# The last two units of the last down projection in halves of the tokens

## Chip, cores and metric

One core of a Trainium2 chip. The metric is the device time of one execution in microseconds, the median of several runs. Engines: TensorE (PE), VectorE (DVE), ScalarE (ACT), GpSimd (POOL), and the sync engine (SP), which issues most DMAs.

## The reference

Three transformer-like blocks over one sequence of 512 tokens with a model width of 1024, in float32. What bears on this case is the very end: the last feed-forward layer and the final norm.

```python
def _rmsnorm(x, gain):
    xf = x.astype(jnp.float32)
    y = xf * lax.rsqrt(jnp.mean(xf * xf, axis=-1, keepdims=True) + RMS_EPS)
    return (y * gain.astype(jnp.float32)).astype(x.dtype)

    for i in range(DEPTH_2):
        ...
        h = _rmsnorm(x, norm_ffn[i])
        x = x + jnp.square(jax.nn.relu(h @ ffn_w1[i])) @ ffn_w2[i]
    return _rmsnorm(x, norm_final)
```

`ffn_w1` is 1024 x 4096 and `ffn_w2` 4096 x 1024. The mean is over the 1024 channels of one token, so the final norm of a token needs all its channels, and of no other token anything.

## The kernel before

**Layout.** Activations lie transposed: the 1024 channels are eight tiles of 128 partitions (KT = 8), and the 512 tokens (S) run along the free axis. X (the residual), Y, AH, AL, HH, HL are [128, 8, 512] tensors in SBUF. PSUM is used as eight banks B[0] to B[7] of 128 x 512 float32, each a bank by itself.

**Matmuls.** Each float32 product is made of three with float32r operands: high part of the weights by high part of the activations, high by low, low by high (lines 337, 338, 339). A *unit* is one output tile of 128 channels for all 512 tokens: 8 x 3 matmuls of 128 x 128 weights and 512 moving columns into one bank. Weights come as a stream of 292 units (NQ = 73 groups of four slots): SP loads a slot of RAW, GpSimd splits it into WH and WL (lines 263 and 268), TensorE uses it. At the end of the kernel the stream has run dry: GpSimd's last split is long done when the last units run.

**Feed-forward.** `mlp` on TensorE (line 677) runs four chunks of the hidden layer. A chunk is eight up-projection units, whose results ScalarE and VectorE turn into HH and HL, and eight down-projection units that use these and alternate between banks 4 and 5 (line 704). A down unit j >= 2 first waits on `yread`, by which VectorE says that it has read the bank two units back. VectorE adds each unit's bank into Y (lines 1738 and, in the last chunk, 1750). In the last chunk of the last layer VectorE also does the following for each tile j (lines 1748 to 1762): multiply Y by RB, the scale of the norm ahead of the layer (1752; the product is linear and relu squared is homogeneous, so that scale is applied behind it), add to X (1758), and add the square of the tile before into SUM (`square_sum`, lines 1433 to 1442; the first four squares at once, after that one by one at 1442). ScalarE squares X into Y (line 1408).

**End.** TensorE multiplies SUM by a matrix of ones into bank 7 (line 990), which puts each token's sum over all channels on every partition. It is a float32 product, not float32r. ScalarE makes the final scale from it in RB with Ln and Exp (`rsqrt`, lines 1003 and 1005). VectorE multiplies each of the eight X tiles by the gain and RB into Y (line 1998, a scalar_tensor_tensor), and SP stores each finished tile of 128 x 512 to `out` (line 238), a run of 2 KB for each partition.

**Order.** All orders are written out by hand. Each engine runs its own list strictly in order, and semaphores tie the lists together: `unit_done` counts units, `fin_xsq` squares, `fin_sum` sums, `fin_stat`, `fin_rb`, `fin_out` the steps of the end.

Of the kernel before, what the change touches and what calls it, by code (L numbers as in the profile page):

```python
# [20 lines left out]
D = 1024  # L21
# [28 lines left out]
UW = S + PAD  # L50
NQ = 73
FFN_CHUNKS = 4

def each(stages, kind, n):
    return [(f"{p}_{kind}", n) for p in stages]
# [98 lines left out]
def build(nc, xT, memT, wstream, vecs, w_f, w_gk, gk_up, pool_w, bands, ident_d, masks_bf, gla_masks, out):  # L154
    ctx = ExitStack()
    with ctx:
# [5 lines left out]
        def sem(name):  # L162

            name = SHARED[name][0] if name in SHARED else name
            if name not in sems:
                sems[name] = ctx.enter_context(nc.semaphore(name))
            return sems[name]

        def nth(name, n):

            return n + SHARED[name][1] if name in SHARED else n
# [54 lines left out]
        @block.sync  # L226
        def _(sp):
            for u in range(4):
                sp.dma_start(RAW[:, u, :], wstream[0, u // 2, u % 2]).then_inc(sem(f"raw_first{u}"), 16)
                sp.dma_start(X[:, 2 * u:2 * u + 2, :], xT[:, 2 * u:2 * u + 2, :]).then_inc(sem(f"x_in{u}"), 16)  # L230
            with sp.Fori(1, NQ) as i:
                for s in range(4):

                    sp.wait_ge(sem(f"raw_split{s}"), nth(f"raw_split{s}", i))
                    sp.dma_start(RAW[:, s, :], wstream[i, s // 2, s % 2]).then_inc(sem(f"raw_in{s}"), 16)
            for t in range(KT):
                sp.wait_ge(sem("fin_out"), nth("fin_out", t + 1))
                sp.dma_start(out[:, t, :], Y[:, t, :]).then_inc(sem("stored"), 16)
            sp.wait_ge(sem("stored"), nth("stored", 16 * KT))


# [83 lines left out]
        def _(pe):  # L325
# [348 lines left out]
            post_stat("o2")  # L674


            def mlp(p, name, before=None, up=UP0, xbanks=(0, 1, 2, 3, 4, 5)):
                def bank_read(j):
                    pe.wait_ge(sem(before), nth(before, xbanks.index(up[j]) + 1))

                def chunk(i, first):
                    q0 = U0[name] // 4
                    if first:
                        quad(U0[name], [B[b] for b in up[0:4]], a_high, a_low, f"{p}_quad", tiles_ready(f"{p}_al"),
                             bank_read if before else None)
                        stat(p)
                        for j in range(4, KT):
                            if up[j] in up[:j]:
                                pe.wait_ge(sem(f"{p}_relu"), nth(f"{p}_relu", up.index(up[j]) + 1))
                            unit(B[up[j]][:], a_high, a_low, n=U0[name] + j)  # L690
                    else:
                        for j in range(KT):
                            if j >= 4:
                                pe.wait_ge(sem(f"{p}_relu"), nth(f"{p}_relu", 8 * i + j - 3))
                            unit(B[j % 4][:], a_high, a_low, slot=j % 4, split=q0 + 4 * i + j // 4 + 1)
                    for j in range(KT):
                        if j >= 2:
                            pe.wait_ge(sem(f"{p}_yread"), nth(f"{p}_yread", 8 * i + j - 1))
                        elif first:
                            pe.wait_ge(sem(f"{p}_relu"), nth(f"{p}_relu", up.index(4 + j) + 1))  # L700

                        def ready(k, i=i):
                            pe.wait_ge(sem(f"{p}_hlow"), nth(f"{p}_hlow", 8 * i + k + 1))
                        unit(B[4 + j % 2][:], h_high, h_low, slot=j % 4,
                             split=q0 + 4 * i + 2 + j // 4 + 1, ready=ready if j == 0 else None)
                chunk(0, True)
                with pe.Fori(1, FFN_CHUNKS - 1) as i:
                    chunk(i, False)
                chunk(FFN_CHUNKS - 1, False)

            mlp("m3", "mlp")
            post_stat("m3")
# [272 lines left out]
                mm(B[5][:], ONES[:], GT[:, 2, :], start=True, stop=True).then_inc(sem("gla_ostat"), 1)  # L985
            pe.wait_ge(sem("c_cg_read"), nth("c_cg_read", 7))
            quad_then_units("cout", 8, h_high, h_low, tiles_ready("gla_low"), "o4_x", COUT_BANKS)
            mlp("f1", "ffn1", "o4_x", UP1, COUT_BANKS)
            pe.wait_ge(sem("fin_sum"), nth("fin_sum", 6))
            mm(B[7][:], ONES[:], SUM, start=True, stop=True).then_inc(sem("fin_stat"), 1)  # L990

# [2 lines left out]
        def _(act):  # L996
# [406 lines left out]
                    gate(2 * h + 2)  # L1403
            normed("f1", "ffn2_1", x_tiles("o4_x"))
            mlp("f1", "ffn1", banks=UP1)
            for t in range(KT):
                act.wait_ge(sem("f1_x"), nth("f1_x", t + 1))
                nc.scalar.activation(Y[:, t, :], X[:, t, :], ACT.Square).then_inc(sem("fin_xsq"), 1)
            rsqrt(RB[:], B[7][:], D, "fin", ("fin_stat", 1))

# [2 lines left out]
        def _(dve):  # L1415
# [3 lines left out]
            def done(ins, name):  # L1419

                count[name] = count.get(name, 0) + 1
                return count[name]
# [296 lines left out]
            y_sum("o2")  # L1719
            x_update("o2", "m3", "mlp_pre")  # L1720

            def mlp(p, name, q=None, gain=None, post=False):
                own(v.memset(Y[:], 0.0).then_inc(sem("dve_step"), 1), "dve_step")

                def up(i):
# [19 lines left out]
                    down(i)  # L1745
                i = FFN_CHUNKS - 1
                up(i)
                for j in range(KT):
                    dve.wait_ge(sem("unit_done"), nth("unit_done", U0[name] + 16 * i + 8 + j + 1))
                    v.tensor_tensor(Y[:, j, :], Y[:, j, :], B[4 + j % 2][:], ALU.add).then_inc(sem(f"{p}_yread"), 1)  # L1750
                    dve.wait_ge(sem(f"{p}_yread"), nth(f"{p}_yread", 8 * i + j + 1))
                    n = done(v.tensor_tensor(Y[:, j, :], Y[:, j, :], RB[:], ALU.mult).then_inc(sem(f"{p}_ys"), 1), f"{p}_ys")
                    if post:
                        if j:
                            add_square(p, j - 1)
                    else:
                        dve.wait_ge(sem(f"{p}_ys"), nth(f"{p}_ys", n))
                        done(v.tensor_tensor(X[:, j, :], X[:, j, :], Y[:, j, :], ALU.add).then_inc(sem(f"{p}_x"), 1), f"{p}_x")
                        if j:
                            if gain:  # L1760
                                low(q, j - 1, gain)
                            square_sum(q, j - 1)
                if post:
                    add_square(p, KT - 1)
                else:
                    if gain:
                        low(q, KT - 1, gain)
                    square_sum(q, KT - 1)
# [223 lines left out]
                    silu_gate(2 * h + 2)  # L1992

            x_add("o4", "cout", "f1", "ffn2_1", COUT_BANKS)
            mlp("f1", "ffn1", "fin")
            dve.wait_ge(sem("fin_rb"), nth("fin_rb", 1))
            for t in range(KT):
                done(v.scalar_tensor_tensor(out=Y[:, t, :], in0=X[:, t, :], scalar=vec("final", t), in1=RB[:],
                                            op0=ALU.mult, op1=ALU.mult).then_inc(sem("fin_out"), 1), "fin_out")
    return nc  # L2000

# [116 lines left out]
```

## Time and profile before

| | |
|---|---|
| median of 3 runs | 1902.31 us (1901.13 to 1903.42) |
| profiled execution, first to last instruction (its span, the only time given for it) | 1898.8 us |
| TensorE busy | 1796.6 us, 95% |
| VectorE busy | 1081.9 us, 57% |
| ScalarE busy | 445.6 us, 23% |
| GpSimd busy | 1062.7 us, 56% |
| DMA | 161.32 MB, 85 GB/s in the mean |

Times in the profile are microseconds from the span's start. PE is the matmul part of TensorE, PEld its weight loads, which overlap. A matmul's duration in a row contains its way through the array, so matmuls in full flow overlap each other in the rows: what each costs is the distance from one start to the next.

### The profile page before, as it was taken

What the parts mean: (1) busy time and instruction counts of PE and PEld (TensorE: products, weight loads), DVE (VectorE), ACT (ScalarE), POOL (GpSimd) and SP (SyncE); (2) the same over time, 40 slices, a digit from 0 to 9 for tenths busy, and PEclk for the clock granted to TensorE, in tenths of its full rate; (3) what the DMA queues carried; (4) which work ended last, traced back from release to release, by engine and by line L of the source; (5) the groups of instructions that cost most, each with busy time, mean ns of one, the idle gap of its engine ahead of it and who ended that gap; (6) DMA issues with size and microseconds to landing.
All of it is one profiled execution on the core that took longest, in us unless ns stands there. A gap on an engine that the chain in (4) does not pass through costs nothing.

```text
span 1898.8 us, 22366 instructions
## 1 busy us (share of the span) xinstructions
PE 1796.6 (95%) x8270; PEld 1452.1 (76%) x8270; DVE 1081.9 (57%) x1193; ACT 445.6 (23%) x889; POOL 1062.7 (56%) x588
## 2 busy tenths in 40 slices
PE   7988797899999997999999999999999999999997
PEld 5866575678888886776888888887887788888885
DVE  7998627581625368236653443595756473526176
ACT  3203723530201023035221110111335320102011
POOL 7543353356766664532666666675343466666662
PEclk9989898899999998999999999999999999999998
DMA  6222121123333332311323333322122223323321
GB/s 216 85 71 67 45 78 56 45 77 92 99 100 93 95 100 67 107 54 41 94 95 100 93 96 99 96 93 78 56 68 67 65 91 100 97 93 99 99 89 45
DMA packets 45181, 161.32 MB, mean 85 GB/s; under 512 B 5152, under 2 KB 5664, under 8 KB 44976
## 3 DMA queue, kind: packets, MB, share of 16 engines
q1 hardware_dynamic: 43776, 157.31, 26.6%
q10 hardware_dynamic: 1328, 2.92, 0.4%
q8 instruction: 57, 0.93, 0.2%
q14 instruction: 20, 0.16, 0.0%
HBM read 158.11 MB, written 2.10 MB: 84 GB/s over the span
## 4 chain that ended last, share of the span: by engine, by line
PE 83%; DVE 12%; ACT 3%; issue 2%; DMA 0%; DVEq 0%; SPq 0%; ACTq 0%
PE bank L337 19%; PE bank L338 19%; PE bank L339 19%; DVE bank L1527 3%; PE bank L372 3%; PE bank L373 2%; PE bank L374 2%; DVE AL L1430 2%; PE bank L917 1%; PE bank L890 1%; PE bank L392 1%; PE bank L892 1%; PE bank L393 1%; PE bank L891 1%; PE bank L394 1%
## 5 line engine op out<-in xcount | busy, mean ns | idle before, releaser
L268 POOL TENSOR_TENSOR WL<-RAW,WH 128x1024 fp32r<-128x1024 f32 x292 | 745.3, 2552 | 24.4
L263 POOL TENSOR_SCALAR WH<-RAW 128x1024 fp32r<-128x1024 f32 x292 | 317.6, 1088 | 778.9 <-PE bank L339 382.8
L337 PE MATMUL bank<-AH,WH 128*128 128x512 f32 x848 | 331.5, 391 | 0.0
L337 PE MATMUL bank<-HH,WH 128*128 128x512 f32 x848 | 331.3, 391 | 0.0
L338 PE MATMUL bank<-HL,WH 128*128 128x512 f32 x848 | 330.0, 389 | 0.0
L339 PE MATMUL bank<-AH,WL 128*128 128x512 f32 x848 | 330.0, 389 | 0.0
L338 PE MATMUL bank<-AL,WH 128*128 128x512 f32 x848 | 330.0, 389 | 0.0
L339 PE MATMUL bank<-HH,WL 128*128 128x512 f32 x848 | 329.9, 389 | 0.0
L1732 DVE TENSOR_TENSOR HL<-TMP,HH 128x512 fp32r<-128x512 f32 x96 | 242.3, 2524 | 4.0 <-ACT HH L1222 0.8
L1217 ACT ACTIVATE TMP<-bank 128x512 f32<-128x512 f32 x96 | 57.3, 596 | 778.9 <-PE bank L339 738.8
L1738 DVE TENSOR_TENSOR Y<-Y,bank 128x512 f32<-128x512 f32 x72 | 49.5, 688 | 309.0 <-PE bank L339 309.0
L1728 DVE TENSOR_TENSOR TMP<-TMP 128x512 f32<-128x512 f32 x96 | 109.7, 1143 | 176.8 <-ACT TMP L1217 176.8
L337 PEld LDWEIGHTS bank<-HH,WH 128*128 128x128 f32 x848 | 159.2, 188 | 36.3 <-DVE HL L1732 3.6
L337 PEld LDWEIGHTS bank<-AH,WH 128*128 128x128 f32 x848 | 159.2, 188 | 35.2 <-issue 2.2
L338 PEld LDWEIGHTS bank<-AL,WH 128*128 128x128 f32 x848 | 159.2, 188 | 33.6 <-issue 0.7
L339 PEld LDWEIGHTS bank<-HH,WL 128*128 128x128 f32 x848 | 159.2, 188 | 33.2
L339 PEld LDWEIGHTS bank<-AH,WL 128*128 128x128 f32 x848 | 159.2, 188 | 33.0
L338 PEld LDWEIGHTS bank<-HL,WH 128*128 128x128 f32 x848 | 159.2, 188 | 32.7
L372 PE MATMUL bank<-AH,WH 128*128 128x512 f32 x224 | 93.6, 418 | 34.3 <-DVE AL L1430 34.3
L373 PE MATMUL bank<-AL,WH 128*128 128x512 f32 x224 | 91.6, 409 | 0.0
L374 PE MATMUL bank<-AH,WL 128*128 128x512 f32 x224 | 91.3, 407 | 0.0
L372 PEld LDWEIGHTS bank<-AH,WH 128*128 128x128 f32 x224 | 45.0, 201 | 49.9 <-issue 20.5
(327 smaller groups left out, 2364.3 us busy)
## 6 DMA issues: line engine op xcount, KB each, us to landing
RAW<-wstream SPq DMA_DIRECT2D x292, 512.0 KB, 3.5
X<-xT SPq DMA_DIRECT2D x4, 512.0 KB, 7.2
out<-Y SPq DMA_DIRECT2D x8, 256.0 KB, 2.1
TMP<-memT ACTq DMA_DIRECT2D x1, 1024.0 KB, 8.2
MIX<-bands ACTq DMA_DIRECT2D x1, 768.0 KB, 5.8
BF<-masks ACTq DMA_DIRECT2D x1, 352.0 KB, 3.1
MIX<-pool_w ACTq DMA_DIRECT2D x1, 256.0 KB, 3.2
GM<-gla_masks ACTq DMA_DIRECT2D x1, 128.0 KB, 3.6
```

The source lines that it names most:

```text
L263: nc.gpsimd.tensor_scalar(WH[:, s, :, :].rearrange("p k n -> p (k n)"), RAW[:, s, :], 1.0, 1.0, ALU.mult, ALU.mult).then_inc(sem("w_high"), 1)
L268: nc.gpsimd.tensor_tensor(WL[:, s, :, :].rearrange("p k n -> p (k n)"), RAW[:, s, :], f32(WH[:, s, :, :].rearrange("p k n -> p (k n)")), A ...
L337: mm(bank, WH[:, slot, k, :], h(k), start=(k == 0), stop=False)
L338: mm(bank, WH[:, slot, k, :], l(k), start=False, stop=False)
L339: last = mm(bank, WL[:, slot, k, :], h(k), start=False, stop=(k == KT - 1))
L372: mm(banks[j][:], wh, h(k), start=(k == 0), stop=False)
L373: mm(banks[j][:], wh, l(k), start=False, stop=False)
L374: last = mm(banks[j][:], wl, h(k), start=False, stop=(k == KT - 1))
L1217: nc.scalar.activation(TMP[:, j % 4, :], B[banks[j] if first else j % 4][:], ACT.Relu).then_inc(sem(f"{p}_relu"), 1)
L1527: ins = v.scalar_tensor_tensor(out=SG[:, cc, :] if j == CONV_W - 1 else acc, in0=U[:, cc, j:j + S], scalar=w, in1=acc, op0=ALU.mult, op1=A ...
L1728: v.tensor_tensor(TMP[:, 4 + j % 2, :], TMP[:, j % 4, :], TMP[:, j % 4, :], ALU.mult).then_inc(sem(f"{p}_hsq"), 1)
L1732: v.tensor_tensor(HL[:, j, :], TMP[:, 4 + j % 2, :], f32(HH[:, j, :]), ALU.subtract).then_inc(sem(f"{p}_hlow"), 1)
```

## The change

The last two down units (tiles 6 and 7) of the last chunk of `f1` are each cut into two halves of 256 tokens. TensorE runs tile 6 and tile 7 for tokens 0 to 255 (banks 4 and 5), then tile 6 and tile 7 for tokens 256 to 511 (banks 6 and 0), 24 matmuls of 256 columns in each of the four groups, 96 instead of 48, and a new semaphore `tail_half` counts the first two groups. The product with ones is made once for each half, into banks 7 and 1; the one for the first half stands on TensorE between the third and the fourth group. VectorE's three steps for a tile, the last two sums and the outputs are done for each half, with the bank itself as the place of the intermediate result in place of Y; the sum of tile 5's square moves behind the first `tail_x`. ScalarE squares each half and makes each half's scale in place in banks 7 and 1. Stores go out by half: two tiles of 256 tokens each, 256 KB, in runs of 1 KB.

```diff
+HALVES = (slice(0, S // 2), slice(S // 2, S))
+TAIL_BANKS = (4, 5, 6, 0)
+TAIL_STAT = (7, 1)
...
-            for t in range(KT):
-                sp.wait_ge(sem("fin_out"), nth("fin_out", t + 1))
-                sp.dma_start(out[:, t, :], Y[:, t, :]).then_inc(sem("stored"), 16)
+            for half, c in enumerate(HALVES):
+                for t in range(0, KT, 2):
+                    sp.wait_ge(sem("fin_out"), nth("fin_out", KT * half + t + 2))
+                    sp.dma_start(out[:, t:t + 2, c], Y[:, t:t + 2, c]).then_inc(sem("stored"), 16)
...
+            def unit_half(bank, h, l, slot, c, done):
+
+                for k in range(KT):
+                    mm(bank[:, c], WH[:, slot, k, :], h(k)[:, c], start=(k == 0), stop=False)
+                    mm(bank[:, c], WH[:, slot, k, :], l(k)[:, c], start=False, stop=False)
+                    last = mm(bank[:, c], WL[:, slot, k, :], h(k)[:, c], start=False, stop=(k == KT - 1))
+                last.then_inc(sem(done), 1)
+
+            def fin_stat(half):
+                pe.wait_ge(sem("tail_sum"), nth("tail_sum", half + 1))
+                mm(B[TAIL_STAT[half]][:, HALVES[half]], ONES[:], SUM[:, HALVES[half]], start=True, stop=True).then_inc(sem("tail_stat"), 1)
...
-                    for j in range(KT):
+                    for j in range(KT - 2 if halved else KT):
...
+                    if halved:
+                        for half, c in enumerate(HALVES):
+                            for j in (KT - 2, KT - 1):
+                                slot = j % 4
+                                if half == 0:
+                                    pe.wait_ge(sem(f"{p}_yread"), nth(f"{p}_yread", 8 * i + j - 1))
+                                    pe.wait_ge(sem(f"raw_split{slot}"), nth(f"raw_split{slot}", q0 + 4 * i + 2 + j // 4 + 1))
+                                unit_half(B[TAIL_BANKS[2 * half + j % 2]], h_high, h_low, slot, c, "unit_done" if half else "tail_half")
+                                if half and j == KT - 2:
+                                    fin_stat(0)
...
-            mlp("f1", "ffn1", "o4_x", UP1, COUT_BANKS)
-            pe.wait_ge(sem("fin_sum"), nth("fin_sum", 6))
-            mm(B[7][:], ONES[:], SUM, start=True, stop=True).then_inc(sem("fin_stat"), 1)
+            mlp("f1", "ffn1", "o4_x", UP1, COUT_BANKS, tail=True)
+            fin_stat(1)
...
-            for t in range(KT):
+            for t in range(KT - 2):
                 act.wait_ge(sem("f1_x"), nth("f1_x", t + 1))
                 nc.scalar.activation(Y[:, t, :], X[:, t, :], ACT.Square).then_inc(sem("fin_xsq"), 1)
-            rsqrt(RB[:], B[7][:], D, "fin", ("fin_stat", 1))
+
+            def tail_square(n):
+                t, c = KT - 2 + n % 2, HALVES[n // 2]
+                act.wait_ge(sem("tail_x"), nth("tail_x", n + 1))
+                nc.scalar.activation(Y[:, t, c], X[:, t, c], ACT.Square).then_inc(sem("tail_sq"), 1)
+
+            def tail_rsqrt(half):
+                o = B[TAIL_STAT[half]][:, HALVES[half]]
+                act.wait_ge(sem("tail_stat"), nth("tail_stat", half + 1))
+                nc.scalar.activation(o, o, ACT.Ln, scale=1.0 / D, bias=vec("eps")).then_inc(sem("tail_ln"), 1)
+                act.wait_ge(sem("tail_ln"), nth("tail_ln", half + 1))
+                nc.scalar.activation(o, o, ACT.Exp, scale=-0.5).then_inc(sem("tail_rb"), 1)
+
+            tail_square(0)
+            tail_square(1)
+            tail_rsqrt(0)
+            tail_square(2)
+            tail_square(3)
+            tail_rsqrt(1)
...
+            def tail_x(p, n):
+
+                t, c = KT - 2 + n % 2, HALVES[n // 2]
+                o = B[TAIL_BANKS[n]][:, c]
+                if n < 2:
+                    dve.wait_ge(sem("tail_half"), nth("tail_half", n + 1))
+                else:
+                    dve.wait_ge(sem("unit_done"), nth("unit_done", 4 * NQ - 3 + n))
+                own(v.tensor_tensor(o, Y[:, t, c], o, ALU.add).then_inc(sem("tail_step"), 1), "tail_step")
+                own(v.tensor_tensor(o, o, RB[:, c], ALU.mult).then_inc(sem("tail_step"), 1), "tail_step")
+                done(v.tensor_tensor(X[:, t, c], X[:, t, c], o, ALU.add).then_inc(sem("tail_x"), 1), "tail_x")
+
+            def tail_sum(half):
+
+                c = HALVES[half]
+                dve.wait_ge(sem("tail_sq"), nth("tail_sq", 2 * half + 1))
+                own(v.tensor_tensor(SUM[:, c], SUM[:, c], Y[:, KT - 2, c], ALU.add).then_inc(sem("tail_step"), 1), "tail_step")
+                dve.wait_ge(sem("tail_sq"), nth("tail_sq", 2 * half + 2))
+                done(v.tensor_tensor(SUM[:, c], SUM[:, c], Y[:, KT - 1, c], ALU.add).then_inc(sem("tail_sum"), 1), "tail_sum")
+
+            def tail_out(half, tiles):
+                c = HALVES[half]
+                dve.wait_ge(sem("tail_rb"), nth("tail_rb", half + 1))
+                for t in tiles:
+                    done(v.scalar_tensor_tensor(out=Y[:, t, c], in0=X[:, t, c], scalar=vec("final", t), in1=B[TAIL_STAT[half]][:, c],
+                                                op0=ALU.mult, op1=ALU.mult).then_inc(sem("fin_out"), 1), "fin_out")
...
+                if tail:
+                    tail_x(p, 0)
+                    square_sum(q, KT - 3)
+                    tail_x(p, 1)
+                    tail_sum(0)
+                    tail_x(p, 2)
+                    tail_out(0, range(0, 4))
+                    tail_x(p, 3)
+                    tail_sum(1)
+                    tail_out(0, range(4, KT))
+                    tail_out(1, range(0, KT))
...
-            mlp("f1", "ffn1", "fin")
-            dve.wait_ge(sem("fin_rb"), nth("fin_rb", 1))
-            for t in range(KT):
-                done(v.scalar_tensor_tensor(out=Y[:, t, :], in0=X[:, t, :], scalar=vec("final", t), in1=RB[:],
-                                            op0=ALU.mult, op1=ALU.mult).then_inc(sem("fin_out"), 1), "fin_out")
+            mlp("f1", "ffn1", "fin", tail=True)
```

## Rows read from the trace of the kernel before

**Rows 1.** The page: busy time by engine; the chain that ended last, by engine.

```profile
PE 1796.6 (95%) x8270; PEld 1452.1 (76%) x8270; DVE 1081.9 (57%) x1193; ACT 445.6 (23%) x889; POOL 1062.7 (56%) x588
...
PE 83%; DVE 12%; ACT 3%; issue 2%; DMA 0%; DVEq 0%; SPq 0%; ACTq 0%
```

**Rows 2.** The chain of waits, 1883 to 1893: start, duration (us), engine, tile, line.

```profile
1884.05 0.70 DVE Y L1750
...
1884.77 0.70 DVE Y L1752
...
1886.23 0.64 ACT Y L1408
...
1886.95 0.71 DVE TMP L1442
...
1887.69 1.64 PE bank L990 x2
...
1889.36 0.70 ACT RB L1003
...
1890.08 0.64 ACT RB L1005
...
1890.81 0.75 DVE Y L1998
```

**Rows 3.** Timeline of VectorE, 1862 to 1899: start, duration (us), operation.

```profile
1867.66 0.69 DVE L1750 TENSOR_TENSOR Y<-Y,bank 128x512 f32<-128x512 f32 x1 [0.90 <-PE bank L339]
...
1873.10 0.69 DVE L1750 TENSOR_TENSOR Y<-Y,bank 128x512 f32<-128x512 f32 x1 [1.44 <-PE bank L339]
...
1875.16 0.68 DVE L1442 TENSOR_TENSOR TMP<-TMP,Y 128x512 f32<-128x512 f32 x1
...
1890.81 5.39 DVE L1998 SCALAR_TENSOR_TENSOR Y<-X,VC,RB 128x512 f32<-128x512 f32 x8 [3.17 <-ACT RB L1005]
```

**Rows 4.** Timeline, 174.3 to 176.5: matmuls of 256 columns and a weight load.

```profile
174.72 0.28 PE L507 MATMUL bank<-HH,WL 128*128 128x256 f32 x1
174.72 0.19 PEld L505 LDWEIGHTS bank<-HH,WH 128*128 128x128 f32 x1
...
175.43 0.28 PE L507 MATMUL bank<-HH,WL 128*128 128x256 f32 x1
```

**Rows 5.** VectorE, 256 wide: groups by shape (last two numbers ahead of the idle: us, mean ns), then timeline.

```profile
L1908 DVE TENSOR_TENSOR TMP<-MIX,bank 128x256 f32<-128x256 f32 x56 | 20.7, 411 | 0.2 <-ACT bank L1336 0.2
...
L1967 DVE SCALAR_TENSOR_TENSOR MIX<-MIX,EL,bank 128x256 f32<-128x256 f32 x4 | 1.9, 482 | 0.1
...
1344.59 0.68 DVE L1896 TENSOR_TENSOR TMP<-bank,MIX 128x512 f32<-128x512 f32 x1
1345.19 0.74 DVE L1908 TENSOR_TENSOR TMP<-MIX,bank 128x256 f32<-128x256 f32 x2
```

**Rows 6.** Timeline, 110.5 to 113: Ln and Exp of ScalarE, 256 wide.

```profile
112.25 0.47 ACT L1117 ACTIVATE TMP<-bank,VC 128x256 f32<-128x256 f32 x1 [16.84 <-PE bank L482]
...
112.77 0.42 ACT L1120 ACTIVATE TMP<-TMP 128x256 f32<-128x256 f32 x1
```

**Rows 7.** Timelines of TensorE around products with ONES, in three places.

```profile
111.20 0.67 PE L480 MATMUL bank<-TMP,ONES 128*128 128x256 f32 x2 [0.69 <-DVE TMP L1602]
...
284.08 1.13 PE L412 MATMUL bank<-TMP,ONES 128*128 128x512 f32 x2 [1.82 <-DVE TMP L1696]
...
1555.54 0.39 PE L374 MATMUL bank<-AH,WL 128*128 128x512 f32 x1
...
1556.86 0.40 PE L338 MATMUL bank<-AL,WH 128*128 128x512 f32 x1
```

**Rows 8.** Stretches: length, busy (count) of PE, PEld, DVE, ACT, POOL, then granted clock, DMA share, GB/s.

```profile
284.00:286.00 2.00, 1.13 (x2) 0.30 (x2) 0.03 (x1) 0.72 (x2) 2.00 (x1) 1.00 0.00 0
...
1884.00:1887.60 3.60, 0.00 (x0) 0.00 (x0) 3.33 (x5) 0.63 (x1) 0.00 (x0) 1.00 0.01 2
1887.60:1889.40 1.80, 1.63 (x2) 0.30 (x2) 0.04 (x1) 0.04 (x1) 0.00 (x0) 0.66 0.00 0
```

**Rows 9.** DMA queue 1, 1890 to 1899, then 3 to 11: packets, MB, share of 16 engines.

```profile
q1 hardware_dynamic: 1152, 2.10, 62.0%
...
q1 hardware_dynamic: 881, 3.22, 99.0%
```

More of the change, by code:

```diff
@@ L674, in _, with mlp, chunk @@
             post_stat("o2")
-            def mlp(p, name, before=None, up=UP0, xbanks=(0, 1, 2, 3, 4, 5)):
+            def unit_half(bank, h, l, slot, c, done):
[7 more added lines that the diff above has]
+                mm(B[TAIL_STAT[half]][:, HALVES[half]], ONES[:], SUM[:, HALVES[half]], start=True, stop=True).then_inc(sem("tail_stat"), 1)
+            def mlp(p, name, before=None, up=UP0, xbanks=(0, 1, 2, 3, 4, 5), tail=False):
                 def bank_read(j):
                     pe.wait_ge(sem(before), nth(before, xbanks.index(up[j]) + 1))
-                def chunk(i, first):
+                def chunk(i, first, halved=False):
                     q0 = U0[name] // 4
@@ L708, in mlp @@
                     chunk(i, False)
-                chunk(FFN_CHUNKS - 1, False)
+                chunk(FFN_CHUNKS - 1, False, tail)
             mlp("m3", "mlp")
@@ L1720, in _, with mlp @@
             x_update("o2", "m3", "mlp_pre")
-            def mlp(p, name, q=None, gain=None, post=False):
+            def tail_x(p, n):
[20 more added lines that the diff above has]
+                                                op0=ALU.mult, op1=ALU.mult).then_inc(sem("fin_out"), 1), "fin_out")
+            def mlp(p, name, q=None, gain=None, post=False, tail=False):
                 own(v.memset(Y[:], 0.0).then_inc(sem("dve_step"), 1), "dve_step")
@@ L1747, in mlp @@
                 up(i)
-                for j in range(KT):
+                for j in range(KT - 2 if tail else KT):
                     dve.wait_ge(sem("unit_done"), nth("unit_done", U0[name] + 16 * i + 8 + j + 1))
@@ L1762, in mlp @@
                             square_sum(q, j - 1)
-                if post:
+                if tail:
[9 more added lines that the diff above has]
+                    tail_out(1, range(0, KT))
+                elif post:
                     add_square(p, KT - 1)
```

## The prediction

> **What bounds the kernel now.** I read the page first: TensorE is busy for 95% of the span and the chain that ended last runs on it for 83%, so until the last projection ends only TensorE's own work sets the time [rows 1]. The change touches only the last 26 us, so the second view is the chain of waits from the end of the last unit [rows 2]: TensorE hands over at 1884.05, and from there everything runs one after the other. Three VectorE steps bring tile 7 into X (1884.05 to 1886.19), ScalarE squares it (1886.23), VectorE adds the square to SUM (1886.95), TensorE multiplies by ONES (1887.69), ScalarE makes the scale with Ln and Exp (1889.36 to 1890.72), VectorE scales eight tiles (1890.81 to 1896.20), and the last store lands with the span's end at 1898.8. That is 14.75 us in which TensorE works for 1.63. Third, VectorE's timeline [rows 3]: units 4 and 5 were read at 1867.66 and 1873.10, 5.44 us apart for 24 matmuls, 0.227 each; VectorE was free again at 1875.84.
>
> **What can shrink.** All durations are from the one profiled execution, whose span is 1898.8 us. The median of the three runs is 1902.31, 3.5 more; I take those 3.5 as what lies around the span and as unchanged. I count from 1873.10, where unit 5 has ended in both kernels. In the kernel before, 25.7 us follow to the end.
>
> **TensorE.** 48 matmuls of 512 columns (1873.10 to 1884.05, 10.95) become 96 of 256. The nearest row has the same weights and the same kind of moving operand, in the memory projections: seven such matmuls start from 174.72 to 175.43, 0.71 for six, or 0.118 each, with a weight load of its own before each [rows 4]. I take 0.119: 96 x 0.119 = 11.4. Bounds are 0.1135 (half of 0.227, 10.9) and 0.125 (12.0). At this spacing the 0.19 us load of the next weights spans more than the matmul before it, and it is hidden all the same in those rows. The first fin_stat stands between the third and fourth group. A 512-column ONES product in full flow pushed the next matmuls back: from 1555.54 to 1556.86 instead of 0.45 later, 0.87 [rows 7]. Half is 0.43; I add 0.17 for the refill behind it, 0.6, bounds 0.4 and 0.9. It waits for tail_sum, so I check that this is early. Half 0 of tile 7 ends at 1873.10 + 5.7 = 1878.8, tail_x takes 1.3, then square and second sum 0.95: 1881.05. TensorE comes there at 1873.10 + 8.55 = 1881.65. The wait costs nothing with 0.6 to spare; beyond that, tail_x(3) and all behind it slip with it. The waits on yread for banks 4 and 5 are long fulfilled: tile 5 is read by 1873.8. Banks 6 and 0 were last read in the up projection. The last group ends at 1873.10 + 11.4 + 0.6 = 1885.1, **1.05 later** than before.
>
> **VectorE before the last group.** A 256-wide two-tensor operation takes 0.411, and two back to back 0.74, so 0.33 for one more, against 0.60 from the start of the 512-wide one ahead to theirs; a 256-wide scalar_tensor_tensor takes 0.48 [rows 5]. In a chain with its own waits a 512-wide step takes 0.72 for 0.69 busy [rows 2], so a half step takes 0.45 and tail_x 1.3. tail_x(0) falls at 1875.95, just after the last sum of tile 4 at 1875.84; the moved sum of tile 5, 0.69, lies between two groups, where VectorE waits. tail_x(2) runs 1881.65 to 1883.0. The half-0 scale comes from ScalarE: stat done about 1882.4, Ln 0.47 and Exp 0.42 [rows 6] give 1883.3. On ScalarE the square of tile 6, half 1, stands behind this scale; it is wanted only at 1886.3, so that costs nothing. An output of half the width I put at 0.40: the run of eight gives (5.39 - 0.75) / 7 = 0.663 for a wide one [rows 2, 3], and the two-tensor spacing falls by 0.27, from 0.60 to 0.33 [rows 5]. Four of them end at 1884.9, 0.2 before the last group does. Queued behind their wait on tail_rb is tail_x(3): that 0.2 is all the slack.
>
> **The new end chain.** tail_x(3) 1885.1 to 1886.4. Square half wide 0.39 plus two gaps of 0.04 and 0.09, second sum at 1886.95. Sum 0.42 and a gap: TensorE starts the closing product at 1887.4. Before, the product took 1.67 to ScalarE's start. The row of the granted clock shows why: full until 1887.6, 0.66 from there to 1889.4, so it fell to the lower level within the product, some 4 us after the last projection matmul [rows 8]. Another 512-wide product after 1.8 us of idle took 1.13 at full clock [rows 7, 8], a 256-wide one 0.67 [rows 7]. Now the idle time ahead is 2.3 us, between the 1.8 that kept the clock and the 4 that did not, and nearer to the first: I take 0.72, bounds 0.67 and 1.1 (all at half clock). ScalarE then starts at 1888.15, and Ln, Exp and gaps take 0.95 (1.45 before): 1889.1. In the meantime VectorE does the other four outputs of half 0, 1887.3 to 1888.95, covered by stat and scale; if those were faster, these 1.6 us would be the bound, so little is to be gained there. Eight half outputs, 7 x 0.40 + 0.48 = 3.3 (bounds 3.0 and 3.5), end at **1892.4**, against 1896.2.
>
> **Stores.** Bytes and count stay, eight of 256 KB; the first two leave under the last group's matmuls and steps. A store's contiguous pieces fall from 2 KB to 1 KB, so it has twice the packets. SP's queue holds nothing but these stores by then (its eight issues take 4.97 us in all, 0.33 each, and wait for VectorE); each now waits for two tiles, 0.8 us of VectorE's time, as long as one tile before (0.66) but for 0.1. Store packets cost 0.62 x 9 us x 16 / 1152 = 0.078 each, load packets of 4 KB 0.99 x 8 x 16 / 881 = 0.144 [rows 9]. With the completion packets taken out, that is about 0.085 and 0.16 us, or some 0.01 fixed and the rest by bytes; a 1 KB packet is then 0.05, and a store 0.8 where it was 0.67. VectorE yields a pair in 0.8, so nothing piles up and the last store ends 2.6 + 0.1 after the last output, at 1895.1. The low bound is no cost; the high one is a packet that costs 0.085 whatever its size, 1.36 a store, a queue of six that ends near 1898.
>
> **Sum.** 11.4 + 0.6 (TensorE) + 2.3 (to the closing product: tail_x, square, sum) + 0.72 + 0.95 + 3.3 + 2.7 = 22.0 against 25.7. Gain 3.7, span 1895.1, median **1898.6**. The 0.2% that a measurement of this kernel can tell from no change is 3.8 us, and the three runs shown lie 2.3 apart; the forecast sits just inside the line.
>
> **Rivals.**
> - *A bigger gain.* Matmuls at 0.118 with a refill of nothing (-0.3), outputs at 0.37 (-0.3), stores at no extra cost (-0.1), product at 0.67: span 1894.3, median 1897.8. For it: each value has a row; against it: all must fall at once, and VectorE's covered 1.6 us caps it.
> - *Closing product at half clock and stores slower.* +0.4, and store packets at 0.065 (1.04 a store, so that the four of half 1 queue behind two of half 0): +0.9. Median 1899.9. For it: 1 KB stores stand in no row. Against it: the clock held after 1.8 us.
> - *The first half comes late.* If the first stat, or its scale, is 1 us later than above, tail_x(3) stands behind tail_out's wait, and all but 0.2 of it is paid: 1899.4. It takes place only if tail_sum passes 1881.65.
> - *Slower: weight loads show.* Every half matmul needs the same full weight load. If matmuls start no closer than the load's 0.19, the 96 take 18.2 instead of 11.4: +6.8, median 1905.4. It decides from 0.157 on, where 96 x 0.038 eats the 3.7. Against it stand the rows at 0.118 [rows 4]. If load and matmul took turns, 0.19 + 0.12 each, it would be 29.8 and 1917. The Trainium skill, "TensorE: Matmul & The Clock Gate", section "Measured speedup vs the span model", says that a weight load overlaps a running matmul only when their row groups differ, and here both take all rows; by that sentence alone this would be the outcome. The trace contradicts it: the load at 174.72 runs beside a full-height matmul, so I give it no more chance than the rest of this rival.
>
> **Chances.** Forecast 0.40 (its own range 1898.0 to 1899.2), bigger gain 0.30, closing product and stores 0.18, late half 0.09, slower 0.03. Faster by over 0.2% (below 1898.5) is the bigger gain and 0.12 of the forecast, 0.42; within 0.2% is the rest but for the last rival, 0.55; slower 0.03. The range goes from 1897.2, the bigger gain and half a microsecond of scatter, to 1900.4, the third case and the same.
>
> **What would show it.** Half matmuls 0.118 to 0.12 apart, the last VectorE read of a bank at 1885.1; four outputs of half 0 done before it and no wait of TensorE for tail_sum; closing product about 0.7 at full clock; last output at 1892.4, last store 2.7 later. Wrong would be: half matmuls at 0.16 or more, VectorE waiting for tail_rb while TensorE has finished the last group, or the stores in a queue that outlasts VectorE by over 3 us.

## The result, and the profile after

The changed kernel takes **1896.93 us** (median of 7 runs, 1894.91 to 1899.65), the kernel before beside it 1901.74 (7 runs, 1900.78 to 1903.42): ratio 0.9976, 95% interval 0.9965 to 0.9986, a gain of some 4.6 us, against 3.7 forecast. It lies 0.3 us below the range. The profiled execution took 1896.55 us, with a span of 1894.8.

The chain of waits of the changed kernel's end, start, duration, engine, tile and line, from the first product with ONES (lines 684 to 686 are the half matmuls, 691 this product):

```profile
1881.62 0.43 PE bank L691 x2
1882.06 0.12 PE bank L684
1882.17 0.12 PE bank L685
1882.29 0.12 PE bank L686
...
1884.80 0.13 PE bank L686
1884.93 0.02 issue
1884.95 0.44 DVE bank L1773
...
1886.34 0.42 ACT Y L1438
...
1886.86 0.44 DVE TMP L1783
...
1887.34 0.71 PE bank L691 x2
1888.07 0.46 ACT bank L1443
1888.55 0.38 ACT bank L1445
...
1888.96 0.48 DVE Y L1789
```

The chain is the one of before [rows 2], in the same order, with VectorE's and ScalarE's steps 0.6 to 0.66 as long. The half matmuls are 0.12 apart though every one has a weight load of its own. The first product costs TensorE 0.43 and nothing behind it: the next group's first matmuls are 0.11 to 0.12 apart at once. The second takes 0.73 to ScalarE's start, against 1.67 before.

VectorE's timeline, with the idle time ahead of an operation and what ended it in brackets:

```profile
1873.03 0.69 DVE L1820 TENSOR_TENSOR Y<-Y,bank 128x512 f32<-128x512 f32 x1 [1.44 <-PE bank L343]
...
1875.97 0.43 DVE L1773 TENSOR_TENSOR bank<-Y,bank 128x256 f32<-128x256 f32 x1 [0.20 <-PE bank L686]
...
1880.75 0.42 DVE L1783 TENSOR_TENSOR TMP<-TMP,Y 128x256 f32<-128x256 f32 x1 [0.22 <-ACT Y L1438]
1881.66 0.43 DVE L1773 TENSOR_TENSOR bank<-Y,bank 128x256 f32<-128x256 f32 x1 [0.48 <-PE bank L686]
...
1882.97 1.66 DVE L1789 SCALAR_TENSOR_TENSOR Y<-X,VC,bank 128x256 f32<-128x256 f32 x4
1884.95 0.43 DVE L1773 TENSOR_TENSOR bank<-Y,bank 128x256 f32<-128x256 f32 x1 [0.32 <-PE bank L686]
...
1887.20 4.98 DVE L1789 SCALAR_TENSOR_TENSOR Y<-X,VC,bank 128x256 f32<-128x256 f32 x12
```

The reader is to see three things. The sum of half 0 ends at 1881.17, and TensorE needs it at 1881.62, so that wait costs nothing. The first four outputs end at 1884.63, and VectorE then waits 0.32 for TensorE: the first half is wholly covered. And the last twelve outputs stand in one row of 4.98: four of half 0 fill the time of product and scale, and end some 0.1 before the scale is ready. The eight of half 1 begin with the scale, at 1888.96 in the chain above.

By stretches, the first number behind the colon of the times being the length, then busy time and count of PE, PEld, DVE, ACT and POOL, granted clock, DMA share and GB/s; and the DMA queue over the end:

```profile
1883.00:1887.00 4.00, 1.92 (x17) 1.71 (x15) 3.40 (x10) 0.83 (x2) 0.00 (x0) 1.00 0.39 131
1887.00:1889.00 2.00, 0.70 (x2) 0.30 (x2) 1.89 (x6) 0.82 (x2) 0.00 (x0) 0.78 0.01 3
1889.00:1891.00 2.00, 0.00 (x0) 0.00 (x0) 2.00 (x6) 0.00 (x0) 0.00 (x0) 0.50 0.90 299
```

```profile
q1 hardware_dynamic: 2176, 2.10, 37.2%
...
out<-Y SPq DMA_DIRECT2D x8, 256.0 KB, 2.2
```

A mean of 0.78 over 1887 to 1889 is full clock for 1.12 of the two microseconds and half for the rest: it fell to the lower level (1.2 GHz) at about 1888.1, just behind the product. The stores have twice the packets of before, run at some 330 GB/s (299 at a DMA share of 0.90), and the last one ends 2.62 us after the last output, which ends at 1892.18.

From unit 5's read (1873.03) to the end of the span (1894.8) it is 21.77 us, against 25.70 before [rows 3] and 22.0 forecast. The difference of 3.9 is made up of +0.97 for TensorE up to the handover of tile 7, -2.75 from there to the first output that needs the last scale (6.76 before, 4.01 now; 0.94 of it is the closing product), -2.17 for the outputs behind that scale (5.39, now 3.22), and next to nothing for the last store.

### The profile page after: what moved, and what is told of

Same layout as the page of the kernel before. It is cut to its first block, busy times and chain, and to the rows that moved or that the text cites. A ratio compares the mean times of both kernels' runs of the same rounds, so it can differ in the third digit from the quotient of the medians.

```text
span 1894.8 us, 22485 instructions
## 1 busy us (share of the span) xinstructions
PE 1796.4 (95%) x8320; PEld 1454.6 (77%) x8320; DVE 1084.1 (57%) x1209; ACT 446.1 (24%) x893; POOL 1061.7 (56%) x588
## 4 chain that ended last, share of the span: by engine, by line
PE 83%; DVE 12%; ACT 3%; issue 2%; DMA 0%; DVEq 0%; SPq 0%; ACTq 0%
PE bank L341 19%; PE bank L343 19%; PE bank L342 19%; DVE bank L1570 3%; PE bank L376 3%; PE bank L377 2%; PE bank L378 2%; DVE AL L1473 2%; PE bank L943 1%; PE bank L916 1%; PE bank L396 1%; PE bank L918 1%; PE bank L397 1%; PE bank L398 1%; PE bank L917 1%
## 5 line engine op out<-in xcount | busy, mean ns | idle before, releaser
L341 PE MATMUL bank<-HH,WH 128*128 128x512 f32 x832 | 325.1, 391 | 0.0
L342 PE MATMUL bank<-HL,WH 128*128 128x512 f32 x832 | 323.8, 389 | 0.0
L343 PE MATMUL bank<-HH,WL 128*128 128x512 f32 x832 | 323.8, 389 | 0.0
```

Of the source, the lines that this page charges most:

```text
L341: mm(bank, WH[:, slot, k, :], h(k), start=(k == 0), stop=False)
L342: mm(bank, WH[:, slot, k, :], l(k), start=False, stop=False)
L343: last = mm(bank, WL[:, slot, k, :], h(k), start=False, stop=(k == KT - 1))
```

## The experiments

In all of them the time counted is that from VectorE's read of unit 5 to the end of the span ("the end" below). Except where the last version says so, everything ahead of it is the same code.

**The changed kernel once more, in five rounds.** No edit.

> The changed kernel once more, unaltered. If the trace's account is the whole gain (3.9 to 4.0 us, span against span), the ratio over more rounds lies near 1 - 4.0/1901.7 = 0.9979 and a median some 4 us under the one of the kernel before; if the runs gain something that the one profiled execution doesn't show, it stays at 0.9976 or below. Tail in the profile as before: VectorE's last bank read 11.9 us after unit 5, end 9.85 us later.

1896.2 us (6 runs) against 1901.97 (28 runs, 1897.86 to 1904.24); ratio 0.9967 (0.9955 to 0.998). The end is 21.89. The ratio is lower than the 0.9979 expected, by 2.3 us: by the expectation's own words that speaks for a gain that the one profiled execution did not show. Its interval just reaches 0.9979, and the eleven runs further below gave 0.9977, so that I take it for scatter. The execution differs from the first execution in one place, the closing product and what follows it:

```profile
1888.92 0.92 PE bank L691 x2
1889.84 0.02 issue
1889.87 0.46 ACT bank L1443
```

0.95 to ScalarE's start instead of 0.73. But the span is 1.7 us longer (1896.5), and 1.5 of that is there long before the change: ScalarE's Ln of the last stage's scale (line 1028) starts at 1562.71 in the first execution, at 1564.19 in this one. At the second stage's Ln the two are already 0.73 apart, and at 259 us 1.27. The rows of ScalarE's timeline, the first execution, then this one:

```profile
199.96 0.69 ACT L1028 ACTIVATE TMP<-bank,VC 128x512 f32<-128x512 f32 x1 [0.45 <-PE bank L616]
...
258.78 0.68 ACT L1219 ACTIVATE Y<-bank,VC 128x512 f32<-128x512 f32 x1
...
1562.71 0.69 ACT L1028 ACTIVATE RB<-bank,VC 128x512 f32<-128x512 f32 x1
```

```profile
200.69 0.69 ACT L1028 ACTIVATE TMP<-bank,VC 128x512 f32<-128x512 f32 x1 [0.45 <-PE bank L616]
...
260.05 0.68 ACT L1219 ACTIVATE Y<-bank,VC 128x512 f32<-128x512 f32 x1
...
1564.19 0.69 ACT L1028 ACTIVATE RB<-bank,VC 128x512 f32<-128x512 f32 x1
```

So these two executions of one kernel lie apart by nearly half of what the change is worth, and most of it arose in the first 290 us. From that last Ln to unit 5's read, the two traces of the kernel before and the three of the changed one all take 310.3 to 310.4 us: the scatter lies ahead of it, and the gain behind it.

**Only the chain by halves.** Units 6 and 7 whole again, TensorE without the block of halves; tile 7's three steps, product, scale, outputs and stores by halves.

```diff
-                    for j in range(KT - 2 if halved else KT):
+                    for j in range(KT):
...
+            fin_stat(0)
             fin_stat(1)
```

> TensorE's units stay whole; only what stands behind tile 7 (three steps, square, sum, product, scale, outputs, stores) runs by halves. My theory is that the gain comes from doing the first half's chain beside TensorE's last 3.3 us, so here VectorE becomes the bound behind 1884.05: 2 x 1.35 + 0.8 + 16 x 0.41 and one gap for the scale, end near 1898.0, gain under 1 us (ratio 0.9993 to 1.0000). The rival, that shorter links of the chain and early stores make the gain by themselves, expects 3 us or more (0.9984).

1901.4 us (10 runs), ratio 0.9997 (0.9988 to 1.0007); the end 25.59. Nothing of the first half is ready before the last unit, so VectorE does all 16 outputs behind the scale:

```profile
1891.79 6.36 DVE L1773 SCALAR_TENSOR_TENSOR Y<-X,VC,bank 128x256 f32<-128x256 f32 x16 [1.48 <-ACT bank L1436]
```

6.36 against 5.39 for eight wide ones [rows 3] eats what the shorter steps give. Halving the chain is worth next to nothing unless the first half is computed early: the interval of this ratio leaves room for 2.3 us at most.

**Only the matmuls by halves.** The kernel before, with the matmuls of units 6 and 7 in two halves of 256 columns, same banks, nothing else.

```diff
+                    for c in (slice(0, S // 2), slice(S // 2, S)):
+                        for k in range(KT):
+                            mm(bank[:, c], WH[:, slot, k, :], HH[:, k, c], start=(k == 0), stop=False)
+                            mm(bank[:, c], WH[:, slot, k, :], HL[:, k, c], start=False, stop=False)
+                            last = mm(bank[:, c], WL[:, slot, k, :], HH[:, k, c], start=False, stop=(k == KT - 1))
```

> Only the last two units' 48 matmuls become 96 of 256 columns, in the same two banks; chain, product, outputs and stores as before. Weight loads hidden: 0.120 apart, units 6 and 7 take 11.5 instead of 10.95, plus 0.5 to 0.6 us in all (ratio 1.0003). If loads showed they would be 0.16 apart or more, plus 4 us.

1902.98 us (10 runs), ratio 1.0001 (0.9992 to 1.0011): no difference that these runs can tell. The timeline of VectorE gives the price of the matmuls more finely:

```profile
1874.66 0.69 DVE L1762 TENSOR_TENSOR Y<-Y,bank 128x512 f32<-128x512 f32 x1 [1.44 <-PE bank L339]
...
1880.48 0.69 DVE L1762 TENSOR_TENSOR Y<-Y,bank 128x512 f32<-128x512 f32 x1 [3.08 <-PE bank L687]
...
1886.24 0.69 DVE L1762 TENSOR_TENSOR Y<-Y,bank 128x512 f32<-128x512 f32 x1 [3.01 <-PE bank L687]
```

Two units take 11.58 instead of 10.95, 0.63 more: that is what the halves cost on TensorE. With the 0.43 of the first product it makes 1.06; in the changed kernel's own trace the handover is 0.97 later than before. The end here was 26.74, more than 25.70 + 0.63, since the closing product took 2.11 to ScalarE's start. That led to the next.

**The closing product at full clock.** The kernel before, with 14 unused matmuls of 512 columns into bank 0 behind the last unit, which end before the sum is ready.

```diff
+            for k in range(14):
+                mm(B[0][:], WH[:, 0, k % KT, :], HH[:, k % KT, :], start=True, stop=True)
             pe.wait_ge(sem("fin_sum"), nth("fin_sum", 6))
```

> The kernel before with 14 extra matmuls (results unused, bank 0) behind the last unit, 3.2 us under VectorE's steps, so that TensorE isn't idle ahead of the closing product. If the clock made that product 0.55 us longer, it now takes 1.1 from its start to ScalarE's instead of 1.67, and the end comes 0.55 earlier; if the length has another reason, nothing changes.

1900.39 us (10 runs), ratio 0.9992 (0.9983 to 1.0001), not told apart from no change by the runs; the end 25.25. The product took 1.17 to ScalarE's start, at a granted clock of 1.00:

```profile
1887.90:1889.00 1.10, 1.05 (x2) 0.30 (x2) 0.00 (x0) 0.00 (x0) 0.00 (x0) 1.00 0.00 0
```

So of the 1.67 before, 0.5 was the clock. It also shows that the clock alone cannot be the gain: the end is 0.45 shorter for it, of 3.9. Against the second trace of the kernel before, which follows, it is 0.93 of 4.4.

**The kernel before once more, in five rounds.** No edit.

> The kernel before, unaltered, for a second trace of its end: 25.7 us from unit 5's read, up to 0.45 more if the clock falls earlier than in the first trace. Ratio 1.0000 within 0.001.

1901.86 us (11 runs) against 1901.06 for the same kernel's 25 other runs, ratio 1.0000 (0.9991 to 1.0009). The chain and the granted clock:

```profile
1887.01 2.09 PE bank L990 x2
...
1889.12 0.69 ACT RB L1003
```

```profile
1887.00:1889.00 2.00, 1.99 (x2) 0.50 (x2) 0.00 (x0) 0.00 (x0) 0.00 (x0) 0.50 0.00 0
```

Here the clock is at the lower level for the whole product, and it takes 2.11 to ScalarE's start where the execution that I had taken 1.67. Idle time ahead of it is the same, 3.7 us. The end is 26.18. Beside it stands the changed kernel **a third time**:

> The changed kernel a third time, unaltered, beside the kernel before. The account of the end gives 3.9 us and up to 0.4 more where the closing product of the kernel before runs wholly at half clock; runs of either kernel scatter by some 1.5 us ahead of the end. So the ratio is expected at 0.9978, within 0.001; 0.9970 or less would say that something outside the end gains too.

1896.94 us (11 runs), ratio to the same 25 runs 0.9977 (0.9968 to 0.9986); the end 21.80, product 0.86. By this pair of traces the change is worth 26.18 - 21.80 = 4.4 us, by the first 25.70 - 21.77 = 3.9, and 0.9977 is 4.4.

**The changed kernel with the clock held up.** 18 unused matmuls of 256 columns behind the last group.

```diff
+            for k in range(18):
+                mm(B[2][:, 0:S // 2], WH[:, 0, k % KT, :], HH[:, k % KT, 0:S // 2], start=True, stop=True)
             fin_stat(1)
```

> The changed kernel with 18 extra matmuls of 256 columns behind the last group (results unused), 2.1 us under VectorE's steps. The closing product took 0.73, 0.95 and more in three traces; if that is the clock falling at a time that varies between executions, it is 0.72 here at a granted clock of 1.00, and the end comes 21.8 us or a little less after unit 5's read.

1896.11 us (7 runs), ratio 0.9973 (0.9962 to 0.9984); the end 21.73, product 0.74 to ScalarE's start (it runs for 0.70 of them). By the ends, 21.73 against 21.77 to 21.89, holding the clock up gives these executions of the changed kernel 0.1 at most; where the product takes 1.26, as in two versions below, it is 0.5.

**The first half late.** fin_stat(0) behind the fourth group instead of ahead of it; VectorE's order stays.

```diff
-                                if half and j == KT - 2:
-                                    fin_stat(0)
...
+            fin_stat(0)
             fin_stat(1)
```

> The changed kernel with TensorE's product for the first half moved behind the fourth group; VectorE's order is unchanged, so the third step chain (tile 7, second half) stands behind the first four outputs, which now wait for a scale made after TensorE's end. From unit 5's read to the span's end the changed kernel took 21.8 us. If the head of VectorE's queue is what the placing protects, TensorE ends 0.4 earlier, but tile 7's second half starts at about 14.6 after unit 5 instead of 11.9: end at 24.5. The rival, that the placing hardly matters because other work fills in, expects 22.2 or less.

One run, 1899.8 us; the end 24.71, 2.9 more than with the product early. VectorE's timeline:

```profile
1886.12 1.66 DVE L1788 SCALAR_TENSOR_TENSOR Y<-X,VC,bank 128x256 f32<-128x256 f32 x4 [2.84 <-ACT bank L1444]
1887.69 0.42 DVE L1772 TENSOR_TENSOR bank<-Y,bank 128x256 f32<-128x256 f32 x1
```

Tile 7's second half is ready at about 1884.8 and stands behind the outputs' wait for the scale until 1887.69. Counted from unit 5's read that is 14.40 instead of 11.92, 2.5 later; the other 0.5 is the clock, as the closing product takes 1.26 to ScalarE's start. Of the parts taken out one at a time this weighs most: the early product costs TensorE 0.43, and without it the end is 2.9 longer all the same. That is its price with VectorE's order as it is. A late product with tile 7's second half put ahead of the four outputs on VectorE was not run, and may lose less.

**Whole tiles stored.** Each tile stored as before, 2 KB runs, once its second half is done.

```diff
+            for t in range(KT):
+                sp.wait_ge(sem("fin_out"), nth("fin_out", KT + t + 1))
+                sp.dma_start(out[:, t, :], Y[:, t, :]).then_inc(sem("stored"), 16)
```

> The changed kernel, but each tile is stored whole (2 KB runs) once its second half is done, so nothing leaves before the second half's outputs. A whole store takes 0.68, VectorE yields one in 0.41: the stores become a queue of 8 x 0.68 from the first output on, end 1.9 us later than in the changed kernel (23.7 from unit 5's read). The rival, that early stores bring nothing because only the last one counts, expects 21.7 to 21.9.

One run, 1899.25 us; the end 23.7, 1.9 more. VectorE's last twelve outputs begin at 1887.97 and end at 1892.95, as in the changed kernel, and then the queue needs 4.55 us instead of 2.62: eight whole tiles finished in 3.2 us come faster than the queue takes them, about 385 GB/s (length of the stretch, the five engines, clock, DMA share, GB/s):

```profile
1894.00:1896.00 2.00, 0.00 (x0) 0.00 (x0) 0.00 (x0) 0.00 (x0) 0.00 (x0) 0.50 1.04 386
```

So the stores by halves are no side matter; half the bytes have to be gone before.

**Runs of 2 KB.** Outputs go to a buffer in which two tiles' halves lie side by side, and `out` is laid out by halves, so that each store has 2 KB runs; the host puts the axes back.

```diff
-                    sp.dma_start(out[:, t:t + 2, c], Y[:, t:t + 2, c]).then_inc(sem("stored"), 16)
+                    sp.dma_start(out[:, half, t:t + 2, :], OUT[:, half, t:t + 2, :]).then_inc(sem("stored"), 16)
```

> The changed kernel with outputs written to another buffer and to an output laid out by halves, so that two half tiles are one run of 2 KB for each partition on both sides (half the packets). My estimate of 0.8 us for a store of 1 KB runs against 0.67 gives 0.1 us at the end (21.7 from unit 5's read); if a packet cost the same whatever its size, stores of 1 KB would take 1.3 and this version would end 1 us or more earlier.

One run, 1897.46 us. Last output to end 2.48 instead of 2.62; a store lands in 2.0 instead of 2.2:

```profile
q1 hardware_dynamic: 1152, 2.10, 33.1%
...
out<-MIX SPq DMA_DIRECT2D x8, 256.0 KB, 2.0
```

By this pair the 1 KB runs cost 0.14, where I had put 0.1. But the other two traces of the changed kernel have 2.53, the last version below, with 2 KB runs too, has 2.52, and a span is known to 0.1 only: what the 1 KB runs cost at the end lies between nothing and 0.14, and is not told from nothing. The end is 22.15 all the same, since the product took 1.26 here, the clock being at the lower level from its start on (it fell some 1.9 us after the last group's last matmul):

```profile
1887.80:1889.10 1.30, 1.22 (x2) 0.50 (x2) 1.30 (x5) 0.00 (x0) 0.00 (x0) 0.50 0.00 0
```

**Quarters.** The first half's two groups in matmuls of 128 columns, to see where weight loads begin to show.

```diff
+                    for q in (slice(0, P), slice(P, 2 * P)):
+                        for k in range(KT):
+                            mm(bank[:, q], WH[:, slot, k, :], h(k)[:, q], start=(k == 0), stop=False)
```

> The changed kernel with the first half's two groups in matmuls of 128 columns (96 in place of 48 of 256). If a matmul costs its columns and 0.012 us, 0.065 apart, 6.3 instead of 5.75 us; if the load of its weights sets a floor, 0.11 or so apart, 10.5 us and the end 4.8 us later. It measures how near the halves already are to that floor.

One run, 1902.28 us; the end 26.6, 4.8 more. TensorE's timeline, start and duration first (the 0.28 contains the way through the array, and the cost is the distance of the starts):

```profile
1879.77 0.28 PE L686 MATMUL bank<-HH,WH 128*128 128x128 f32 x1
1879.88 0.27 PE L687 MATMUL bank<-HL,WH 128*128 128x128 f32 x1
1879.99 0.28 PE L688 MATMUL bank<-HH,WL 128*128 128x128 f32 x1
1880.11 0.28 PE L686 MATMUL bank<-HH,WH 128*128 128x128 f32 x1
```

0.111 apart, where half of 0.120 would be 0.06: something that does not shrink with the columns sets the pace. That it is the weight load, one for each matmul, fits but is not shown, as no run has 128 columns without it. 256 columns at 0.120 stand just above that floor, and it shows in the ends: halves cost 0.63 us (only the matmuls by halves, above), and quarters in half of the matmuls 4.8 more. The Trainium skill, "TensorE: Matmul & The Clock Gate", section "LDWEIGHTS (loading the stationary operand)", gives a load of P columns as P / 1.2 ns, by which 128 columns take an estimated 107 ns; the measured 0.111 agrees with it. The rule of that page that stood against the change in the prediction (it is in the section "The mechanism", and not in the one named there) does not hold here: loads of 0.19 us over all rows run beside matmuls over all rows, or they could not stand 0.12 apart.

**Three links fewer in the chain.** The runs showed what is left on the path: three VectorE steps, square, two sums, product, scale, eight outputs. This one has the 2 KB stores, and three edits more (they go with a change of order: the sum of tile 6's second square stands ahead of tile 7's steps). Y times RB and its sum into X are done for tiles 6 and 7 ahead, between the groups, so that the bank needs only two steps. ScalarE multiplies X by the gain ahead (GX), so that an output is a two-tensor product. And tile 7's square goes into the closing product as a second operand, in place of a VectorE sum.

```diff
+                    mm(o, ONES[:], SUM[:, HALVES[1]], start=True, stop=False)
+                    pe.wait_ge(sem("tail_sq"), nth("tail_sq", 4))
+                    mm(o, ONES[:], Y[:, KT - 1, HALVES[1]], start=False, stop=True).then_inc(sem("tail_stat"), 1)
...
-                own(v.tensor_tensor(o, Y[:, t, c], o, ALU.add).then_inc(sem("tail_step"), 1), "tail_step")
...
+            def prepare(t):
+                n = done(v.tensor_tensor(Y[:, t, :], Y[:, t, :], RB[:], ALU.mult).then_inc(sem("tail_step"), 1), "tail_step")
+                dve.wait_ge(sem("tail_step"), nth("tail_step", n))
+                own(v.tensor_tensor(X[:, t, :], X[:, t, :], Y[:, t, :], ALU.add).then_inc(sem("tail_step"), 1), "tail_step")
...
+                nc.scalar.activation(GX[:, t, c], X[:, t, c], ACT.Copy, scale=vec("final", t)).then_inc(sem("tail_gx"), 1)
...
+                    done(v.tensor_tensor(OUT[:, half, t, :], GX[:, t, c], B[TAIL_STAT[half]][:, c], ALU.mult).then_inc(sem("fin_out"), 1), "fin_out")
```

> Built on the changed kernel with stores in runs of 2 KB, and three links taken off the end chain: X + Y x RB of tiles 6 and 7 is made ahead, so two VectorE steps stand behind a bank in place of three; ScalarE multiplies X by the gain ahead, so an output is a two-tensor product (0.33 apart in place of 0.39); and for the second half TensorE adds the square of tile 7 in the product itself, so VectorE's last sum goes. Sum: 0.46 + 0.57 + 8 x 0.06 = 1.5 us earlier than the 21.8 of the changed kernel, 20.3 from unit 5's read, and full clock at the closing product. If the end were bound by something that this leaves alone (the DMA queue, the clock), it would stay above 21.3.

1895.25 us (6 runs, 1894.26 to 1896.6), ratio to before 0.9966 (0.9954 to 0.9978); the end 20.13. Its chain of waits:

```profile
1885.33 0.44 DVE bank L1783
1885.80 0.43 DVE X L1784
1886.26 0.42 ACT Y L1447
1886.72 0.71 PE bank L699 x2
1887.46 0.46 ACT bank L1453
1887.94 0.38 ACT bank L1455
1888.34 0.42 DVE MIX L1807
```

From handover to product 1.39 instead of 2.39, and eight outputs in 2.74 instead of 3.22. It is 1.6 to 1.8 us better than the changed kernel by the traces (21.77, 21.89 and 21.80), 1.7 by the medians on one chip (1896.94), though the intervals of the two ratios, each against before, still overlap.

## Why the prediction was right or wrong

**The changed kernel's end came out close to its forecast, term by term.** From unit 5's read: TensorE 11.92 (forecast 12.0), to the closing product 2.39 (2.3), product 0.73 (0.72), Ln, Exp and gaps 0.89 (0.95), eight outputs 3.22 (3.3), last store 2.62 (2.7); sum 21.8 against 22.0, span 1894.8 against 1895.1. Half matmuls from 1873.03 to the handover, less the 0.43, come to 0.120 each (0.119 taken). Two sizes were off within TensorE's term, and in part hid each other: the first product costs 0.43, not 0.6, since there is no refill behind it, and the matmuls 0.09 more in all. The 0.73 of the closing product was in part luck. The prediction placed its 2.3 us of idle time between a product that kept the clock after 1.8 and one that did not after 4; but after the same 2.4 us of idle time the product took 0.73, 0.95 and 0.86 in the three traces of the changed kernel and 1.26 in the one with 2 KB stores. The four outputs of half 0 ended 0.32 ahead of the last group (0.2 forecast), and the sum of half 0 0.45 before TensorE came (0.6).

**What failed is the other side of the subtraction**, the step "In the kernel before, 25.7 us follow to the end", and with it the gain of 3.7 and the width of the range. It holds two errors.
- *The 25.7 of before* was one execution's, and with it the closing product's 1.67. Three traces of this 512-wide product, with some 3.7 us of idle time ahead, gave 1.67, 2.11 and 2.11 (one of them with halved matmuls). I had read in [rows 8] that the clock fell within the product; that should have told me that the moment of the fall decides. The mean of 0.66 over 1.8 us is full clock up to about 1888.2, so the first 0.5 us of the product still ran at it, and a fall ahead of its start costs an estimated 0.5 more; 0.44 was measured. Then before is 26.2 and the gain 4.4. That is +0.5 to the gain; the changed side being 0.2 shorter makes up the rest of 3.7 to 4.4.
- *"Those 3.5 as what lies around the span."* What lies around the span is 1.7 to 1.9 us in every run here but one with 2.0 (1896.55 - 1894.8, 1902.94 - 1901.1). The profiled execution of before was one of the shorter ones, by its span and these 1.8 about 1900.6, 1.7 below the three runs' median. Carrying the 3.5 over did no harm to the median, as it amounts to subtracting the gain from a median; but it hid how far single executions lie apart, and the range got "half a microsecond of scatter" where 28 runs of the kernel before span 6.4 us. The median of its first three runs, 1902.31, was itself 0.6 above that of all seven.

Of the 1.7 us between 1898.6 and 1896.93, 0.6 is that starting median and some 0.7 the gain; the last 0.4 is within what a median of seven such runs moves by. So the term alone does not carry the median out of the range: with a gain of 4.4 and nothing else changed it would be 1897.9. That it came to lie 0.3 below took the high starting median and some scatter too, and a range with room for neither. The likeliest of my three cases was within 0.2%; it is faster by over 0.2% in the median, though the interval (0.9965 to 0.9986) holds the line.

**The rivals.** *A bigger gain* came nearest by its time, 1897.8, but hardly by its reasons: matmuls were at 0.120, not 0.118, outputs at 0.39, not 0.37, and what the stores cost, 0.14 at most, these traces cannot tell from nothing. Of that list the missing refill is what came true for certain. *Closing product at half clock* is real and depends on the execution: to ScalarE's start 0.73, 0.95, 0.86 in three traces of the changed kernel, 1.26 in the one with 2 KB stores. Its other half, the queue that piles up, was not there. *The first half late* did not happen: VectorE had 0.32 to spare; made to happen in full, it costs 2.5, and 0.5 by the clock. *Weight loads show* did not happen at 256 columns; at 128 there is a floor of 0.111 that the loads would explain.

What stays open: why the clock falls at different times behind the projection's last matmul (4.2 us after it in the first trace of the kernel before, 3.2 in the first of the changed one, 1.9 in the one with 2 KB stores), and what makes the first 290 us scatter. Nothing here changed either, and neither is explained.

## What to carry to other kernels

When the end of a kernel is a chain of short steps behind the last big product, cut the last tiles by the axis along which the final norm is independent, and order the pieces so that the whole first half is finished under the second half's matmuls; the statistic's product among them pays back several times its 0.43 us here, while halving the chain without reordering the matmuls gave next to nothing. Before subtracting a gain from a median, ask which terms of the kernel *before* vary between executions: a product that begins near a fall of the clock is one of them. And set the range by how far medians of so few runs move, not by the certainty of the terms.

## What was unexpected of the hardware

- The same 512-column float32 product took 1.67 or 2.11 us to its consumer after the same 3.7 us of idle time, at a mean granted clock of 0.66 and 0.50, and 1.17 at 1.00 behind matmuls that kept TensorE busy. At 256 columns it took 0.73 to 1.26 after the same 2.4 us.
- With full-height weights loaded before each, float32r matmuls are 0.227 apart at 512 columns, 0.120 at 256, 0.111 at 128.
- Stores of 256 KB in 1 KB runs instead of 2 KB: about 330 GB/s against some 385, and yet 2.53 to 2.62 us from the last output to the end against 2.48 and 2.52.
- Identical code ahead of the change reaches the same point (the Ln at about 1563 us) anywhere from 1561.7 to 1564.7 us over the traces.
